# A third of the token projection moved into the input normalisation, and the meta rows projected in three column groups

**Profile.** How to read it: one execution, slowest core, us unless ns; L and a number is a source line. 1 busy time by engine, 2 the same in 40 slices (tenths; PEclk the granted TensorE clock), 3 DMA queues, 4 the chain that set the end, 5 groups by cost and what they waited for, 6 DMA issues and landing times. The chain is left out here.

```text
span 1333.2 us, 18238 instructions
## 1 busy us (share of the span) xinstructions
PE 1189.8 (89%) x5971; PEld 656.7 (49%) x5972; DVE 717.0 (54%) x1923; ACT 422.6 (32%) x785; POOL 415.2 (31%) x467
## 2 busy tenths in 40 slices
PE   4899999999999669989899989999469999999980
PEld 3455655445555346766666764555343333333320
DVE  7215599999996058637777423224632323222237
ACT  6224210031111412115554311112134445444417
POOL 0001012104679422128880025441112332223210
PEclk9999899999999758858999989999569999999995
DMA  9400000001101200022000034342525798888355
GB/s 365 167 16 1 1 1 1 0 16 35 45 32 34 49 0 1 4 55 104 2 1 1 2 147 158 127 158 91 224 64 174 232 313 277 280 256 248 79 145 202
DMA packets 35710, 136.92 MB, mean 103 GB/s; under 512 B 9594, under 2 KB 12202, under 8 KB 30778
## 3 DMA queue, kind: packets, MB, share of 16 engines
q1 hardware_dynamic: 28154, 108.79, 22.1%
q0 software_dynamic: 7488, 27.27, 8.7%
HBM read 101.24 MB, written 34.80 MB: 102 GB/s over the span
## 5 line engine op out<-in xcount | busy, mean ns | idle before, releaser
L436 PE MATMUL p<-hT,p_wfm 128*128 128x512 f32 (+1 forms) x624 | 206.6, 494 | 2.1 <-PEq L106 2.1
L2194 PE MATMUL p_G<-p_wgu,p_xT 128*64 x416 | 186.3, 601 | 0.4 <-ACT p_xT L2119 0.4
L2196 PE MATMUL p_G<-p_high_gu,p_xT 128*64 128x512 f32 x416 | 186.3, 601 | 0.0
L450 PE MATMUL p<-p_wtm,hT 128*128 128x399 f32 (+1 forms) x480 | 164.9, 502 | 0.0
L436 PEld LDWEIGHTS p<-hT,p_wfm 128*128 128x128 f32 x624 | 105.5, 192 | 103.6 <-issue 103.6
L450 PEld LDWEIGHTS p<-p_wtm,hT 128*128 128x128 f32 (+1 forms) x480 | 85.5, 180 | 76.7 <-issue 14.0
L2015 POOL DMA_INDIRECT sum_rows<-p_ys,p_dest_of x26 | 55.2, 2122 | 199.5 <-DVE p_ys L2056 199.5
L2129 ACT COPY p_high_gu<-p_wgu 128x1024 f32 x104 | 101.0, 1042 | 39.7 <-issue 36.3
L2194 PEld LDWEIGHTS p_G<-p_wgu,p_xT 128*64 128x64 f32 x416 | 55.4, 138 | 110.5 <-issue 110.5
L580 DVE TENSOR_SCALAR_CACHE_REDUCE key_bias<-p_score,p_trial 128x272 bf16<-128x272 f32 (+4 forms) x155 | 108.4, 759 | 1.1
L2218 PE MATMUL p_Y<-p_wd,p_heT 128*64 x208 | 95.1, 600 | 3.2 <-DVE p_high_d L2072 3.2
(11 more groups left out here) (455 smaller groups left out, 2052.3 us busy)
## 6 DMA issues: line engine op xcount, KB each, us to landing
p_wgu<-in_w_gu SPq DMA_DIRECT2D x16, 2048.0 KB, 9.4
p_wd<-in_w_down SPq DMA_DIRECT2D x16, 1024.0 KB, 12.6
p_wfm<-in_w_fm SPq DMA_DIRECT2D x13, 512.0 KB, 3.7
p_wtm<-in_w_tm SPq DMA_DIRECT2D x8, 598.5 KB, 16.3
p_x<-in_x SPq DMA_DIRECT2D x9, 512.0 KB, 8.9
h_rows<-p_x SPq DMA_DIRECT2D x9, 512.0 KB, 15.5
p_h<-h_rows SPq DMA_DIRECT2D x9, 512.0 KB, 3.6
h_rows<-p_h SPq DMA_DIRECT2D x9, 512.0 KB, 2.6
```

The source lines that it names most:

```text
L436: mm = nc.tensor.matmul(ps[3 * u + c][:, 0:b - a], w[:, u, k, :], m.hT[:, k, a:b], start=k == 0, stop=k == KD - 1)
L450: mm = nc.tensor.matmul(bank["tokens", n][0:rows, 0:TG], stream, m.wtm[:, k, g * TG:(g + 1) * TG], start=k == 0, stop=k == KD - 1)
L2194: nc.tensor.matmul(pG[u][low, :], xT[:, u, k, low], wgu[:, ds(slot, 1), k, :].rearrange("p a n -> p (a n)"), start=k == 0, stop=k == KD - 1)
L2196: mm = nc.tensor.matmul(pG[u][high, :], xT[:, u, k, high], high_gu[:, u, k, :], start=k == 0, stop=k == KD - 1)
```

**Starting point.**

| what | value |
|---|---|
| time, median of 3 runs | 1331.98 (1330.32 to 1332.61) |
| span of the profiled execution | 1333.2 |
| PE busy | 1189.8 (89%) |
| DVE busy | 717.0 (54%) |
| POOL busy | 415.2 (31%) |
| token matmuls, L450, 480 passes for 30 tiles | 164.9 busy |
| feature matmuls, L436, 624 passes for 13 tiles | 206.6 busy |

**Computes.**

```
h  = layer_norm(x, ln_in_g, ln_in_b)                 # (1168, 1024)
c  = split_cols(h @ w_in + b_in)                     # all projections
raw    = einsum('bthi,bsi->bths', qi, ki_all)        # 4 index heads of 32
iscore = einsum('bth,bths->bts', wi, relu(raw))      # wi is a column of c
iscore = where(admissible, iscore, -inf)
_, sel = top_k(iscore, n_sel)
```

**Change tried.** The nine token tiles of group 2 are computed in the first stage: TensorE turns tile t and then projects tile t-1 into one of four further PSUM banks, and VectorE adds the bias on its way to `tm`. The weights of group 2 (in two transfers) and the bias are loaded right after the second row tile; the other two groups' weights later, as before. In the second stage nothing stands between the scores of two tiles. The token tile of the meta rows is one instead of three: the three column groups go to output partitions 0, 32 and 64 of one bank, as 24 matmuls with 16 columns of stationary operand each, and ScalarE takes them out with three copies.

```diff
@@ -144,7 +144,10 @@
         m.wfm = al("wfm", [P, 2, KD, P])
         x = al("x", [P, TT + 1, D])
         pT = [ctx.enter_context(nc.psum_tensor(f"p1_T{i}", [P, 4, P], F32)) for i in range(4)]
-        gbT_in, consts_in, w_in = sem("gbT_in"), sem("consts_in"), sem("w_in")
+        pK = [ctx.enter_context(nc.psum_tensor(f"p1_K{i}", [P, 512], F32)) for i in range(4)]
+        gbT_in, consts_in, w_in, wtm_last_in, btm_in = sem("gbT_in"), sem("consts_in"), sem("w_in"), sem("wtm_last_in"), sem("btm_in")
+        tm_ready, tm_done = sem("tm_ready"), sem("tm_done")
+        last = slice(2 * TG, 3 * TG)
         x_in = [sem(f"x_in{t}") for t in range(TT + 1)]
         dve_own, var_ready, std_ready, moments_ready = sem("dve_own"), sem("var_ready"), sem("std_ready"), sem("moments_ready")
         normal_ready, turned, low_copied, high_copied = sem("normal_ready"), sem("turned"), sem("low_copied"), sem("high_copied")
@@ -162,12 +165,15 @@
                     if t == 0:
                         sp.dma_start(gbT[:, :, :], d["ln_in_gbT"]).then_inc(gbT_in, 16)
                         sp.dma_start(m.const[:, :], d["consts"]).then_inc(consts_in, 16)
+                    if t == 1:
+                        for k in range(0, KD, 4):
+                            sp.dma_start(m.wtm[:, k:k + 4, last], d["w_tm"][:, k:k + 4, last]).then_inc(wtm_last_in, 16)
+                        sp.dma_start(m.btm[:, :], d["b_tm"].partition_broadcast(P)).then_inc(btm_in, 16)
                 sp.dma_start(x[0:META, TT, :], d["x"][TOK:ALL, :]).then_inc(x_in[TT], 16)
                 for u in range(2):
                     sp.dma_start(m.wfm[:, u, :, :], d["w_fm"][u, :, :, :]).then_inc(w_in, 16)
                 for k in range(KD):
-                    sp.dma_start(m.wtm[:, k, :], d["w_tm"][:, k, :]).then_inc(m.wtm_in, 16)
-                sp.dma_start(m.btm[:, :], d["b_tm"].partition_broadcast(P)).then_inc(m.wtm_in, 16)
+                    sp.dma_start(m.wtm[:, k, 0:2 * TG], d["w_tm"][:, k, 0:2 * TG]).then_inc(m.wtm_in, 16)
                 for t in range(TT):
                     sp.wait_ge(normal_ready, t + 1)
                     sp.dma_start(m.h0_dram[t * P:(t + 1) * P, :], x[:, t, :]).then_inc(m.normal_out, 16)
@@ -201,6 +207,12 @@
                         ins = nc.vector.tensor_scalar(m.hT[:, 4 + k, at:at + rows], pT[2 * (t % 2) + 1][:, k, 0:rows],
                                                       gbT[:, 0, 4 + k:5 + k], gbT[:, 1, 4 + k:5 + k], ALU.mult, ALU.add)
                     ins.then_inc(high_copied, 1)
+
+                def token_rows(t):
+                    if t == 0:
+                        dve.wait_ge(btm_in, 16)
+                    dve.wait_ge(tm_ready, t + 1)
+                    nc.vector.tensor_tensor(m.tm[:, t, last], pK[t % 4][:, 0:TG], m.btm[:, last], ALU.add).then_inc(tm_done, 1)
                 moments(0)
                 inverse(0)
                 dve.wait_ge(gbT_in, 16)
@@ -208,7 +220,11 @@
                     moments(t)
                     inverse(t)
                     high_features(t - 1)
+                    if t >= 3:
+                        token_rows(t - 3)
                 high_features(TT)
+                for t in range(TT - 2, TT):
+                    token_rows(t)
             @block.scalar
             def _(act):
@@ -241,8 +257,7 @@
             @block.tensor
             def _(pe):
-                pe.wait_ge(consts_in, 16)
-                for t in range(TT + 1):
+                def turn(t):
                     rows = rows_of(t)
                     pe.wait_ge(normal_ready, t + 1)
                     for b in range(2):
@@ -252,6 +267,23 @@
                             mm = nc.tensor.transpose(pT[2 * (t % 2) + b][:, k, 0:rows], x[0:rows, t, (4 * b + k) * P:(4 * b + k + 1) * P],
                                                      cols(m, "ident")[0:rows, 0:rows])
                         mm.then_inc(turned, 1)
+
+                def tokens(t):
+                    if t == 0:
+                        pe.wait_ge(wtm_last_in, 32)
+                    pe.wait_ge(low_copied, t + 1)
+                    pe.wait_ge(high_copied, t + 1)
+                    if t >= 4:
+                        pe.wait_ge(tm_done, t - 3)
+                    for k in range(KD):
+                        mm = nc.tensor.matmul(pK[t % 4][:, 0:TG], m.hT[:, k, place(t):place(t) + P], m.wtm[:, k, last],
+                                              start=k == 0, stop=k == KD - 1)
+                    mm.then_inc(tm_ready, 1)
+                pe.wait_ge(consts_in, 16)
+                turn(0)
+                for t in range(1, TT + 1):
+                    turn(t)
+                    tokens(t - 1)
 SK = 2 * P
@@ -344,13 +376,13 @@
         n_relu = HI * sum(len(key_spans(t)) for t in range(TT))
-        others = [(t, g) for t in range(TT + 1) for g in range(2)]
+        others = [(t, g) for t in range(TT) for g in range(2)]
         order = []
         for t in range(TT):
             fill = 0
-            order += [("tokens", t, 2), ("scores", t, 0)] + [("tokens", *x) for x in others[:fill]]
+            order += [("scores", t, 0)] + [("tokens", *x) for x in others[:fill]]
             others = others[fill:]
-        order += [("tokens", MT, 2)] + [("tokens", *x) for x in others]
+        order += [("tokens", MT, 0)] + [("tokens", *x) for x in others]
         groups = [(t, g) for kind, t, g in order if kind == "tokens"]
         uses = [("features", i) for i in range(6)]
@@ -388,9 +420,8 @@
                 nc.gpsimd.tensor_copy(bass.AP(qiz, 0, [[NSEQ * P, P], [P + SLEN, NSEQ], [1, SLEN]]),
                                       m.fm[:, F_QI, PROMPT:ALL].rearrange("p (i t) -> p i t", t=SLEN)).then_inc(qiz_ready, 1)
-                pool.wait_ge(m.wtm_in, 16 * (KD + 1))
                 for n, (t, g) in enumerate(groups):
-                    rows, c = rows_of(t), slice(g * TG, (g + 1) * TG)
+                    rows, c = rows_of(t), slice(g * TG, (g + 1) * TG) if t < MT else slice(0, TP)
                     pool.wait_ge(tm_copied, n + 1)
                     nc.gpsimd.tensor_tensor(m.tm[0:rows, t, c], m.tm[0:rows, t, c], m.btm[0:rows, c], ALU.add).then_inc(bias_added, 1)
@@ -442,13 +473,16 @@
                 def token_tile(n):
                     t, g = groups[n]
-                    rows = rows_of(t)
                     if n == 0:
-                        pe.wait_ge(m.wtm_in, 16 * (KD + 1))
+                        pe.wait_ge(m.wtm_in, 16 * KD)
                     for k in range(KD):
-                        stream = m.hT[:, k, q_cols(t)] if rows == P else m.hT[:, k, 0:META]
-                        mm = nc.tensor.matmul(bank["tokens", n][0:rows, 0:TG], stream, m.wtm[:, k, g * TG:(g + 1) * TG],
-                                              start=k == 0, stop=k == KD - 1)
+                        if t < MT:
+                            mm = nc.tensor.matmul(bank["tokens", n][:, 0:TG], m.hT[:, k, q_cols(t)], m.wtm[:, k, g * TG:(g + 1) * TG],
+                                                  start=k == 0, stop=k == KD - 1)
+                        else:
+                            for c in range(3):
+                                mm = nc.tensor.matmul(bank["tokens", n][32 * c:32 * c + META, 0:TG], m.hT[:, k, 0:META],
+                                                      m.wtm[:, k, c * TG:(c + 1) * TG], start=k == 0, stop=k == KD - 1)
                     mm.then_inc(tm_ready, 1)
                 def free(i):
@@ -515,7 +549,12 @@
                 def token_copy(n):
                     t, g = groups[n]
                     act.wait_ge(tm_ready, n + 1)
-                    nc.scalar.copy(m.tm[0:rows_of(t), t, g * TG:(g + 1) * TG], bank["tokens", n][0:rows_of(t), 0:TG]).then_inc(tm_copied, 1)
+                    if t < MT:
+                        ins = nc.scalar.copy(m.tm[:, t, g * TG:(g + 1) * TG], bank["tokens", n][:, 0:TG])
+                    else:
+                        for c in range(3):
+                            ins = nc.scalar.copy(m.tm[0:META, MT, c * TG:(c + 1) * TG], bank["tokens", n][32 * c:32 * c + META, 0:TG])
+                    ins.then_inc(tm_copied, 1)
                 n_raw = n_tm = 0
                 act.wait_ge(m.normal_out, 16 * TT)
                 for kind, t, g in order:
@@ -555,7 +594,6 @@
                 def scores(t):
                     nonlocal n_raw
-                    dve.wait_ge(bias_added, groups.index((t, 2)) + 1)
                     for a, b in key_spans(t):
                         for h in range(HI):
                             n_raw += 1
```

**Forecast.** TensorE was taken to bound both stages where the change acts, with the scores then limited by VectorE and ScalarE. The terms 31.5 - 2 - 35 - 11 give -16.5 us, so 1316 us, range 1310 to 1323.

**After the run.** Faster: a run takes 1.1% less time than it did.

| what | before | after |
|---|---|---|
| time, median | 1332.30 (4 runs, 1330.32 to 1334.42) | 1315.33 (4 runs, 1314.61 to 1316.26) |
| ratio after / before, 95% interval | | 0.9885 [0.9857, 0.9912] |
| span of the profiled execution | 1333.2 | 1314.4 |
| PE busy | 1189.8 (89%) | 1183.6 (90%) |
| DVE busy | 717.0 | 721.5 |

What follows compares the result with a forecast made beforehand.

Steps and rivals of the forecast that it cites:

- The first stage becomes TensorE's: First stage: nine token tiles plus transposes make TensorE the limit; second stage starts at about 75 instead of 43.45, 31.5 us later.
- TensorE arrives at full clock: Start of the second stage: TensorE comes in without a pause and at full clock, giving back about 2 us.
- The scores lose less than nine tiles: Second stage's scores: limited by VectorE and ScalarE once nothing stands between; 35 us less, not all 49 us.
- The meta rows: Second stage: three token tiles become one, three column groups in the time of one, 5.5 us for 16.5, saving 11 us.
- VectorE's search stays off the path: Second stage: the bit search starts about 6 us sooner and had 21.7 us of slack, so it doesn't set the end.
- its last convolution, overlapping more of the search: End of the second stage: GpSimd's last convolution overlaps more of VectorE's search and may lose a microsecond.
- The opposite case: First stage at half clock costs 45 us more, column groups don't overlap, second gives nothing back: 1370 us; slower given 0.03.

**Why the prediction was right, and which sizes it missed.**

**The cause.** The kernel is 17.0 us faster (16.0 us when it was measured again), because the second stage ends sooner by 14.8 us in the trace, and TensorE, which with GpSimd's last convolution behind it sets that end, has less to do in the second stage and does more in the first, where it used to wait. Each half was run by itself. Merging the meta rows' three token tiles into one with three column groups, alone, ended the second stage 10.3 us sooner and gave 1321.78 us (ratio to the kernel before 0.9909 [0.9874, 0.9943]). Moving the nine tiles into the first stage, alone, ended it 6.1 us sooner and gave 1325.82 us (0.9967 [0.9945, 0.9989]). So the smaller edit, three tiles of 16 rows, brought the larger part, also when it comes second: with the nine tiles already moved it is worth 8.7 us, and the move 4.5 with the tiles already merged. Alone the two add up to 16.4 us and together they give 14.8; where the 1.6 us go was not found.

**The first stage becomes TensorE's.** It was forecast that TensorE, which had waited 1.56 us in each tile of rows, would become the limit and that the second stage would start 31.5 us later. It started 30.1 us later (73.56 for 43.45). A round of transposes and one token tile takes 6.2 us (the tiles start 6.24 us apart, at 22.93 and 29.17). The first token tile ran partly at the lower clock (7.45 us for 5.53): its weight loads start 0.67 us apart, and from 18.7 us on about half that.

**TensorE arrives at full clock.** Two microseconds were forecast to come back; the first two feature tiles take 31.6 us for 33.7. The weight loads of the kernel before, at the start of this stage (start, us, engine, line, operation):

```profile
45.29 0.34 PEld L436 LDWEIGHTS p<-hT,p_wfm 128*128 128x128 f32 x1 [0.52 <-issue]
46.14 0.34 PEld L436 LDWEIGHTS p<-hT,p_wfm 128*128 128x128 f32 x1 [0.52 <-issue]
...
48.21 0.19 PEld L436 LDWEIGHTS p<-hT,p_wfm 128*128 128x128 f32 x1 [0.24 <-issue]
48.64 0.19 PEld L436 LDWEIGHTS p<-hT,p_wfm 128*128 128x128 f32 x1 [0.24 <-issue]
```

They are 0.86 us apart, and from 47.8 us on 0.43. In the changed kernel they are 0.43 us apart from the second on. The profile puts the granted clock at 1.00 in both stretches, so here it is the spacing that shows the lower level and not the clock's column. The Trainium skill ("TensorE: Matmul & The Clock Gate", Part 1) has an idle array run at 1.2 GHz and a busy one at 2.4 GHz; the two spacings, after a first stage in which TensorE waited in each tile, agree with it, one being twice the other.

**The scores lose less than nine tiles.** It was said that only about 35 of 49 us would be saved there, as the scores alone are limited by VectorE and ScalarE. From the end of the first two feature tiles to the meta rows' matmul it is 43.3 us for 77.2, so 34.0 less. Busy time in this stretch, first before and then after:

```profile
77.20:154.40 77.20, 77.20 (x329) 45.97 (x328) 31.73 (x67) 28.00 (x69) 9.24 (x9) 0.95 0.02 8
```

```profile
105.20:148.40 43.20, 42.75 (x184) 36.01 (x184) 31.73 (x67) 26.31 (x60) 0.00 (x0) 0.56 0.04 13
```

The columns after the length are PE, PEld, DVE, ACT and POOL, then the granted clock. VectorE's 31.73 us are the same and now fill three quarters of the stretch. What the prediction left out is the clock: it is granted at 0.56 instead of 0.95. With nothing between, TensorE runs the scores at the lower level, 1.2 GHz, from about 111 us to their end. The stretch has two parts with different limits. In the changed kernel these are the scores of the prompt rows, and then those of the sample rows:

```profile
106.60:139.40 32.80, 32.80 (x126) 26.65 (x125) 30.28 (x63) 24.75 (x56) 0.00 (x0) 0.56 0.04 16
139.40:149.50 10.10, 10.10 (x56) 9.12 (x57) 1.90 (x5) 1.22 (x4) 0.00 (x0) 0.50 0.00 1
```

And in the kernel before, those of the sample rows:

```profile
145.30:155.50 10.20, 10.20 (x61) 9.15 (x61) 1.81 (x4) 1.53 (x4) 0.00 (x0) 0.57 0.01 2
```

During the prompt scores VectorE is busy 30.28 of 32.80 us, so it is the limit there, as was said, and the lower clock can cost little. During the sample scores VectorE is busy 1.90 of 10.10 us, and ScalarE waits 9.8 us, in four places, for TensorE's scores of these rows: there TensorE at the lower clock is the limit, and not the two engines that the prediction named. The change didn't bring this, as the kernel before had the same 10.2 us at 0.57. With one token tile between the scores of two tiles the second and third heads of the sample scores started 1.67 us apart, and in the changed kernel 3.16.

**The meta rows.** Three column groups in the time of one were forecast, from two matmuls in different column halves that started together, worth 11 us. The mechanism was right: in the changed kernel three weight loads start at once, and with all eight matmuls of one column group ahead of the next group's the same 24 matmuls took 15.08 us for 7.17 and the kernel 1325.10 us (0.9944). The size of the one tile was off, 7.17 us instead of 5.5, and of the three, 17.7 instead of 16.5, as both begin at the lower clock behind the sample scores (0.50 granted in the changed kernel up to about 151 us); the difference is 10.5 us for the 11 forecast. At full clock, with the token tiles between the scores, the merged tile took 5.55 us for 48 passes, while one of the 16-pass tiles takes about 5.4. The Trainium skill ("TensorEngine Tiling (Array Packing)", Key Properties) says that different tiles can do their weight loads and matmuls in parallel; this case's trace agrees, and adds that the order in the queue decides it.

**VectorE's search stays off the path.** It was forecast to start about 6 us sooner; it starts 5.9 us sooner (150.52 for 156.47), and VectorE's wait ahead of its last scaling shrinks from 21.7 to 10.8 us. That the margin is real and not large was shown by putting one token tile between the scores of two tiles: TensorE finished the features 15.9 us sooner, the search started 26.5 us later, and the second stage ended 4.4 us later than in the changed kernel (438.94 for 434.55; the kernel took 1322.35 us). The second stage ends with the later of two chains, and emptying the stretch of the scores lets the search start early enough to stay the shorter one.

**GpSimd.** It was forecast that its last convolution, overlapping more of the search, would lose a microsecond; from the last feature copy to the third stage it is 8.6 us for 7.7. The overlap costs more than that: the convolution takes 32.7 us (from 396.12) for 28.5 (from 415.43). Most of it is hidden, because it starts 1.6 us after the last copy of its feature tile begins, and in the kernel before, held up by the convolution ahead of it, 5.2 us after.

**What the sum didn't hold.** Forecast were 16.5 us less, and the trace up to the third stage shows 14.8. The measured 17.0 is nearer to the forecast than its parts are; that is luck, within the noise (the interval of the ratio, 0.9857 to 0.9912, is 11.7 to 19.1 us) and with the help of the third stage, which the change doesn't touch: from its first transfer to the store of the sample state 137.0 us before, 133.0 and 132.8 in two profiles of the changed kernel, and 135.2 to 137.7 in those of four variants. Of the 4.0 us between before and the changed kernel 2.2 lie in the middle of that stage (66.0 us for 63.8, granted clock 0.86 in both) and 1.6 in its last part (33.5 us at a granted clock of 0.60 for 31.9 at 0.64); the cause wasn't found. The range of 1310 to 1323 us held. The opposite case, a first stage at half clock and column groups that don't overlap, did not occur; its 1370 us counts the 35 us of the scores as still saved (1332 + 31.5 + 45 - 2 - 35 = 1371.5), which the forecast did not say.

**What to carry to other kernels.**

Where a stationary operand has few columns (16 here), several such matmuls can go to different column groups, and they should alternate in the queue; the same instructions sorted by group took twice as long here, 15.08 us for 7.17. When a stage has two long chains (here TensorE with GpSimd, and a search on VectorE), moving work is worth what it does to the later end: filling TensorE's idle time among the scores made TensorE 15.9 us earlier and the end of the stage 4.4 us later. And work put into another stage's waits isn't free there: nine tiles of about 5.5 us cost 30.1 us in the first stage and saved 34.0 in the second.

**What the runs showed of the hardware that was not expected.**

VectorE and GpSimd slow each other down at the end of the second stage. In the changed kernel both are at work between 404 and 420 us; start, us, engine, line and operation:

```profile
406.66 1.48 DVE L650 SCALAR_TENSOR_TENSOR p_score<-p_late_score,p_best,p_score 128x912 f32<-128x912 f32 x1
...
408.18 1.76 DVE L651 TENSOR_SCALAR key_bias<-p_score 128x912 bf16<-128x912 f32 x1
...
411.37 3.48 POOL L450 TENSOR_SCALAR p_part<-fm,p_wc 128x518 f32<-128x518 f32 x1
...
415.07 2.06 DVE L650 SCALAR_TENSOR_TENSOR p_score<-p_late_score,p_best,p_score 128x1040 f32<-128x1040 f32 x1
```

With one token tile between the scores of two tiles, GpSimd is done at 404.6, and the same VectorE operations run alone:

```profile
427.68 1.17 DVE L650 SCALAR_TENSOR_TENSOR p_score<-p_late_score,p_best,p_score 128x912 f32<-128x912 f32 x1
428.88 0.63 DVE L651 TENSOR_SCALAR key_bias<-p_score 128x912 bf16<-128x912 f32 x1
...
434.23 1.30 DVE L650 SCALAR_TENSOR_TENSOR p_score<-p_late_score,p_best,p_score 128x1040 f32<-128x1040 f32 x1
```

1.76 us for 0.63 is the largest case in these rows. GpSimd's 518-column product takes 3.48 us here and 1.59 us in an earlier convolution of the same kernel. It wasn't alone there either: at 310.98 us it ran beside one of VectorE's counts of the bit search (912 columns, f32 to bf16, at 310.83), which took 1.16 us, as it does at 271.85 us with GpSimd idle. So which of VectorE's operations runs beside it decides whether the two slow each other down. The Trainium skill ("GPSIMD Engine Reference", Specifications) has GpSimd share its SBUF interfaces with VectorE, in contention with VectorE instructions in a 2-port mode or with two SBUF inputs. L650, with two such inputs, agrees; that L651, with one, is in a 2-port mode is something no row here shows.

TensorE's granted clock is 0.56 in a stretch where its busy time is put at 42.75 of 43.2 us. In the same stretch its weight loads wait 4.6 us, in 21 places, for ScalarE to free a bank, and VectorE is the limit of the first part, so such a busy share isn't a measure of how hard the array works, and the clock is to be read beside it.
